# One transformer layer on eight cores: waits reordered in the first pass, and a head's last turns, its folding and its scores moved within the steps of the second

**Profile.** The page is one execution under the profiler, slowest core; times in us unless marked ns, Lnnn a source line. Parts: engine busy times, 40 slices in busy tenths (PEclk is TensorE's granted clock), DMA queues, the critical chain, the costliest instruction groups (busy, mean ns, idle before and its releaser), DMA issues.

```text
span 760.8 us, 11379 instructions; the slowest of 8 cores (755.1 to 760.8 us)
## 1 busy us (share of the span) xinstructions
PE 735.8 (97%) x4397; PEld 643.6 (85%) x4397; DVE 450.5 (59%) x720; ACT 398.3 (52%) x589; POOL 160.0 (21%) x201
## 2 busy tenths in 40 slices
PE   5999899999999989999999999998999999999998
PEld 4878799999999877788888888887789999988996
DVE  4788456666665674554655445465767667654531
ACT  4665444343533354765657575666544655544430
POOL 1012357525252301232231313131300000000000
PEclk9999899999999999999999999999999999999999
DMA  8975586464656496547608061525226577646511
GB/s 233 279 249 160 126 240 160 132 161 131 151 137 144 96 270 203 153 118 228 165 19 231 29 153 52 156 64 172 84 88 216 177 264 248 207 138 211 162 63 55
DMA packets 57829, 120.32 MB, mean 158 GB/s; under 512 B 4016, under 2 KB 32944, under 8 KB 55856
## 3 DMA queue, kind: packets, MB, share of 16 engines
q1 hardware_dynamic: 57776, 119.59, 54.8%
HBM read 104.83 MB, written 14.75 MB: 157 GB/s over the span
## 4 chain that ended last, share of the span: by engine, by line
PE 80%; DVE 7%; DMA 6%; issue 2%; POOL 2%; ACT 1%; SPq 1%; DVEq 0%; ACTq 0%
PE banks L116 18%; PE banks L118 18%; PE banks L117 18%; PE banks L1896 4%; PE banks L1895 4%; PE banks L1893 4%; PE banks L1794 2%; DVE w_lo L266 2%; PE banks L1808 2%; DMA r_spare<-in_weights 2%; PE banks L1815 2%; PE banks L535 2%; PE banks L1761 2%; PE banks L1782 1%; PE banks L1785 1%
## 5 line engine op out<-in xcount | busy, mean ns | idle before, releaser
L116 PE MATMUL banks<-w_hi,x_hi 128*128 128x512 f32 (+1 forms) x632 | 227.2, 359 | 0.2 <-DVE w_lo L266 0.2
L118 PE MATMUL banks<-w_hi,x_lo 128*128 128x512 f32 (+1 forms) x632 | 222.8, 353 | 0.0
L117 PE MATMUL banks<-w_lo,x_hi 128*128 128x512 f32 (+1 forms) x632 | 222.7, 352 | 0.0
L118 PEld LDWEIGHTS banks<-w_hi,x_lo 128*128 128x128 f32 x632 | 120.4, 191 | 17.3
L116 PEld LDWEIGHTS banks<-w_hi,x_hi 128*128 128x128 f32 x632 | 120.8, 191 | 16.0 <-issue 0.6
L117 PEld LDWEIGHTS banks<-w_lo,x_hi 128*128 128x128 f32 x632 | 120.8, 191 | 15.4
L261 DVE TENSOR_TENSOR w_lo<-raw,w_hi 128x1024 fp32r<-128x1024 f32 x48 | 56.9, 1221 | 21.6 <-ACT w_hi L246 21.4
L246 ACT CAST w_hi<-raw 128x1024 fp32r<-128x1024 f32 x48 | 48.2, 1048 | 23.1 <-DMA raw<-in_weights 12.2
L318 DVE TENSOR_TENSOR x_lo<-x_raw,x_hi 128x1024 fp32r<-128x1024 f32 (+1 forms) x34 | 46.5, 1369 | 9.4 <-ACT x_hi L313 9.3
L313 ACT CAST x_hi<-x_raw 128x1024 fp32r<-128x1024 f32 (+1 forms) x34 | 33.9, 997 | 30.0 <-PE banks L118 25.0
L251 ACT ACTIVATE w_hi<-raw,w 128x512 fp32r<-128x512 f32 x56 | 36.8, 718 | 18.1 <-DMA raw<-in_weights 14.0
(11 more groups left out here) (248 smaller groups left out, 1618.6 us busy)
## 6 DMA issues: line engine op xcount, KB each, us to landing
raw<-in_weights SPq DMA_DIRECT2D x100, 512.0 KB, 5.6
x_raw<-in_x_t SPq DMA_DIRECT2D x30, 512.0 KB, 6.4
p_x_tok<-in_x_tok SPq DMA_DIRECT2D x16, 512.0 KB, 7.4
keys<-p_turned SPq DMA_DIRECT2D x16, 512.0 KB, 4.2
a_cb<-gate_sums SPq DMA_DIRECT2D x8, 1024.0 KB, 6.7
kst<-keys SPq DMA_DIRECT2D x14, 512.0 KB, 6.8
values<-p_v_stage SPq DMA_DIRECT2D x16, 256.0 KB, 4.2
a_v_raw<-values SPq DMA_DIRECT2D x4, 1024.0 KB, 10.3
```

The source lines that it names most:

```text
L116: nc.tensor.matmul(out, l_hi, r_hi, start=first, stop=False)
L117: nc.tensor.matmul(out, l_hi, r_lo, start=False, stop=False)
L118: return nc.tensor.matmul(out, l_lo, r_hi, start=False, stop=last)
```

**Timings so far.**

| what | before |
|---|---|
| device time, two runs | 760.5 and 801.38 us (median 780.94) |
| profiled execution: its time / span of the slowest core | 762.51 / 760.8 us |
| spans of the 8 cores | 755.1 to 760.8 us |
| TensorE matmul busy | 735.8 us, 97% |
| VectorE / ScalarE / GpSimd busy | 59% / 52% / 21% |
| DMA | 120.32 MB, mean 158 GB/s |
| chain that ended last | PE 80%, DVE 7%, DMA 6%, POOL 2%, issue 2% |

**Reference program.**

```python
def reference(x, lower_bounds, norm1_w, w_in, ...):
    h = rms_norm(x, norm1_w[l])
    proj = jnp.einsum('bsd,dc->bsc', h, w_in[l])
    hq, hf, hi, hg, fq, fk, fv, ff = jnp.split(proj, SPLIT_POINTS, axis=-1)
    o_a = hgrn2_mixer(hq, hf, hi, hg, lbs[l], hgrn_norm_w[l])
    o_b = fox_mixer(fq, fk, fv, ff, fox_f_bias[l], q_norm_w[l], k_norm_w[l])
    mix = jnp.concatenate([o_a, o_b], axis=-1)
    x = x + jnp.einsum('bsc,cd->bsd', mix, w_out[l])
    h2 = rms_norm(x, norm2_w[l])
    u = jax.nn.relu(jnp.einsum('bsd,df->bsf', h2, w_up[l]))
    x = x + jnp.einsum('bsf,fd->bsd', u * u, w_down[l])

def hgrn2_mixer(q, f_pre, i_in, g, lb, norm_w):
    f = lb + (1.0 - lb) * jax.nn.sigmoid(f_pre)      # forget gate; key = 1 - f
    # S_t = diag(f_t) S_{t-1} + (1 - f_t) i_t^T ; o_t = S_t^T q_t
...
def fox_mixer(q, k, v, f_logit, f_bias, q_norm_w, k_norm_w):
    qh = rms_norm(heads(q), q_norm_w) * (FOX_HEAD_DIM ** -0.5)
    kh = rms_norm(heads(k), k_norm_w)
    c = jnp.cumsum(log_sigmoid(f_logit + f_bias), axis=-1)
    s = jnp.einsum('bhqd,bhkd->bhqk', qb, kh) + (cb[..., :, None] - c[..., None, :])
    p = jax.nn.softmax(jnp.where(mask, s, -jnp.inf), axis=-1)
    o = jnp.einsum('bhqk,bhkd->bhqd', p, vh)
```

**Change tried.** The first pass: the sigmoid of the own forget gates counts its bank free at once (`acc_free`) and no longer VectorE's product behind it; on VectorE the two `forget` calls go between and behind the weight cuts of FV, with `weigh_heads(FK, 0)` ahead of the last cut; GpSimd takes the root of key 0 ahead of the blanking of two tiles; TensorE turns key 0 right behind `job(FV, 0)`, and the gates' transposes stand in the middle of and behind `job(FV, 1)`. The second pass: in an odd step `turn(h, 4, 5)` goes behind the last half product, so just ahead of the next step's `gather`; in an even step the next head's scores 0 and 1 come first, then both halves of HF, then `values(h - 1, 4, 5)`; `fold(h - 1)` goes from the middle of the even step to the start of the odd one, and `copy_out` and `finish` follow it. In the first steps and in the last head some halves, cuts and projections change places, as the diff shows.

```diff
@@ -606,8 +606,8 @@
...
     x_tok_in = [sem(f"x_tok_in{k}") for k in range(OWN + 1)]
-    squared, sig_done, f_sig, f_step, weighed, head_sums, head_rstd, normed_done, turn_hi = (sem(n) for n in (
-        "squared_heads", "sig_done", "f_sig", "f_step", "weighed", "head_sums", "head_rstd", "normed_done", "turn_hi"))
+    squared, sig_done, f_step, weighed, head_sums, head_rstd, normed_done, turn_hi = (sem(n) for n in (
+        "squared_heads", "sig_done", "f_step", "weighed", "head_sums", "head_rstd", "normed_done", "turn_hi"))
     turn_ready, turn_out, g_step, gate_read = (sem(n) for n in ("turn_ready", "turn_out", "g_step", "gate_read"))
@@ -739,9 +739,9 @@
...
             rstd_of_heads(FQ, n)
+        rstd_of_heads(FK, 0)
         within.blank_levels(pool)
-        for n in range(OWN):
-            rstd_of_heads(FK, n)
+        rstd_of_heads(FK, 1)
         token_rstd(OWN)
@@ -817,17 +817,18 @@
...
         square_x(OWN)
-        sigmoid(HF0, 0, within.f_tok[:, 0], f_sig, 0)
-        sigmoid(HF0, 1, within.f_tok[:, 1], f_sig, 1)
+        for n in range(OWN):
+            act.wait_ge(c.acc_free, JOB[(HF0, n)])
+            sigmoid(HF0, n, within.f_tok[:, n], c.acc_free, n)
         act.wait_ge(c.dve_made, 9)
...
             square_heads(FK, n)
+        tiles.cut_hi(act, c, OWN)
+        copy_turn(TURNS)
         within.copy_turned(act, OWN)
-        copy_turn(TURNS)
-        tiles.cut_hi(act, c, OWN)
         within.copy_turned(act, OWN + 1)
@@ -882,9 +883,9 @@
...
             dst = within.f_tok[:, n]
-            dve.wait_ge(f_sig, n + 1)
-            nc.vector.tensor_tensor(dst, dst, c.one_less[:], ALU.mult).then_inc(c.acc_free, 1)
             dve.wait_ge(c.acc_free, JOB[(HF0, n)] + 1)
+            nc.vector.tensor_tensor(dst, dst, c.one_less[:], ALU.mult).then_inc(f_step, 1)
+            dve.wait_ge(f_step, 2 * n + 1)
             nc.vector.tensor_tensor(dst, dst, c.lb[:], ALU.add).then_inc(f_step, 1)
@@ -1001,19 +1002,21 @@
...
         low_turn(0)
-        forget(0)
-        forget(1)
         dve.wait_ge(ff_hi, 1)
         nc.vector.tensor_tensor(ff_lo_at, c.ff, ff_hi_at.bitcast(F32), ALU.subtract).then_inc(ff_ready, 1)
-        cut_lo(nc, dve, c, FV)
-        low_turn(1)
+        cut_lo(nc, dve, c, FV, (0, 1))
+        forget(0)
+        cut_lo(nc, dve, c, FV, (2,))
         weigh_heads(FK, 0)
+        cut_lo(nc, dve, c, FV, (3,))
         norm_heads(FK, 0)
         weigh_heads(FK, 1)
+        forget(1)
+        low_turn(1)
+        tiles.cut_lo(dve, OWN)
         norm_heads(FK, 1)
+        low_turn(TURNS)
         value(0)
-        tiles.cut_lo(dve, OWN)
-        low_turn(TURNS)
         value(1)
@@ -1101,10 +1104,12 @@
...
         job(FV, 0)
-        pe.wait_ge(f_step, OWN)
+        turn(TURNS)
+        job(FV, 1, range(DT // 2))
+        pe.wait_ge(f_step, 2)
         within.turn_tokens(pe, OWN)
-        turn(TURNS)
-        job(FV, 1)
+        job(FV, 1, range(DT // 2, DT))
+        pe.wait_ge(f_step, 4)
         within.turn_tokens(pe, OWN + 1)
@@ -1147,8 +1152,8 @@
...
 USES += [("mix", 0, 0), ("score", FH - 1, 0), ("score", FH - 1, 1), ("mix", 0, 1)] + [("score", FH - 1, r) for r in range(2, PIECES)]
-USES += [("turn", FH - 1, k) for k in range(4)] + [("mix", 0, 2)] + [("turn", FH - 1, k) for k in range(4, PIECES)]
-USES += [("mix", 0, 3), ("mix", 0, 4)] + [("quarter", 0, j) for j in range(len(QUARTERS))]
+USES += [("turn", FH - 1, k) for k in range(PIECES)]
+USES += [("mix", 0, j) for j in (2, 3, 4)] + [("quarter", 0, j) for j in range(len(QUARTERS))]
 USE = {use: i for i, use in enumerate(USES)}
@@ -1318,9 +1323,9 @@
...
         for s in range(EARLIER):
+            decayed_key(s - 1)
             if s % 2 == 0:
                 cut_values(s // 2)
-            decayed_key(s - 1)
             low_logs(s)
@@ -1417,39 +1422,40 @@
...
             h = s // 2
-            if 1 <= s < EARLIER - 1:
+            if 2 <= s < EARLIER - 1:
                 tiles.cut_hi(act, c, SECOND + s + 1)
...
                 if h >= 1:
-                    copy_out(h - 1)
                     forget(s)
...
                     total_of_between()
+                if h >= 1:
+                    copy_out(h - 1)
                 probs(h, 0)
...
                 probs(h, 1)
-                if s == 0:
-                    forget(1)
-                else:
+                if s > 0:
                     high_logs(s)
...
                 high_probs(h, 0, 1)
+                forget(s)
                 if s == 1:
+                    tiles.cut_hi(act, c, SECOND + 2)
                     exponent(0)
-                else:
-                    forget(s)
                 high_probs(h, 2, 3)
...
                     cut_hi(nc, act, c, OUT0, (0, 1))
+                    high_probs(h, 4, 5)
                 if s > 1:
...
                     cut_hi(nc, act, c, OUT0, (2,))
-                high_probs(h, 4, 5)
+                else:
+                    high_probs(h, 4, 5)
                 high_logs(s)
@@ -1464,11 +1470,11 @@
...
         high_probs(h, 0, 1)
+        high_probs(h, 2, 3)
         square_heads(1)
-        high_probs(h, 2, 3)
+        high_probs(h, 4, 5)
+        high_mix(2)
         cut_hi(nc, act, c, OUT1, (0,))
-        high_mix(2)
-        high_probs(h, 4, 5)
         cut_hi(nc, act, c, OUT1, (1,))
@@ -1641,49 +1647,47 @@
...
                 forget(s)
-                score(h, 2, 3)
-                finish(h - 1)
-                score(h, 4)
+                score(h, 2, 3, 4)
                 inputs(s)
...
             else:
-                if s == 1:
-                    tiles.cut_lo(dve, SECOND + 2)
+                if h >= 1:
+                    finish(h - 1)
                 low_probs(h, 0, 1)
...
                 forget(s)
+                if s == 1:
+                    tiles.cut_lo(dve, SECOND + 2)
                 low_probs(h, 2, 3)
...
                     cut_lo(nc, dve, c, OUT0, (0,))
+                if s == EARLIER - 1:
+                    low_probs(h, 4, 5)
                 inputs(s)
+                carry_total(s)
                 if s == EARLIER - 1:
-                    cut_lo(nc, dve, c, OUT0, (1,))
+                    cut_lo(nc, dve, c, OUT0, (1, 2))
                 else:
-                    carry_total(s)
-                low_probs(h, 4, 5)
-                if s == EARLIER - 1:
-                    carry_total(s)
-                    cut_lo(nc, dve, c, OUT0, (2,))
+                    low_probs(h, 4, 5)
         h = FH - 1
...
         low_mix(1)
-        score(h, 3)
+        score(h, 3, 4, 5)
+        newer_state()
         finish(h - 1)
-        score(h, 4, 5)
-        newer_state()
-        cut_lo(nc, dve, c, OUT0, (3,))
         low_probs(h, 0, 1)
         sum_heads(0)
+        cut_lo(nc, dve, c, OUT0, (3,))
+        low_probs(h, 2, 3)
         gated(0)
         sum_heads(1)
-        low_probs(h, 2, 3)
+        low_probs(h, 4, 5)
         low_mix(2)
+        gated(1)
         cut_lo(nc, dve, c, OUT1, (0,))
-        low_probs(h, 4, 5)
-        gated(1)
         cut_lo(nc, dve, c, OUT1, (1,))
@@ -1717,7 +1721,7 @@
...
     def _(pe):
-        def half(g, s, i):
+        def half(g, s, i, quarter=None):
 
@@ -1725,8 +1729,10 @@
...
                 ds = range(DT // 2) if i == 0 else range(DT // 2, DT)
+                if quarter is not None:
+                    ds = ds[quarter * (DT // 4):(quarter + 1) * (DT // 4)]
                 m = tiles.product(pe, c, acc[0 if g == HF else 1][:], g, SECOND + s, s == 0 and g == HF, ds)
-                if i == 1:
+                if ds[-1] == DT - 1:
                     m.then_inc(c.f_ready if g == HF else c.i_ready, 1)
@@ -1920,7 +1926,7 @@
...
             h = s // 2
-            if s > 2:
+            if s > 2 and s % 2 == 1:
                 half(HF, s, 0)
@@ -1929,8 +1935,9 @@
...
                 scores(0, 0, 1, 2)
-                half(HF, 1, 1)
+                half(HF, 1, 1, 0)
                 scores(0, 3, 4, 5)
+                half(HF, 1, 1, 1)
                 half(HI, 0, 1)
@@ -1940,21 +1947,23 @@
...
                 values(0, 2, 3)
+                half(HF, 2, 0)
                 turn(0, 4, 5)
-                half(HF, 2, 0)
             elif s % 2 == 0:
-                values(h - 1, 4, 5)
                 if s == BETWEEN + 1:
...
                 scores(h, 0, 1)
+                if s > 2:
+                    half(HF, s, 0)
                 half(HF, s, 1)
+                values(h - 1, 4, 5)
                 scores(h, 2, 3)
-                fold(h - 1)
                 half(HI, s, 0)
...
             else:
+                fold(h - 1)
                 turn(h, 0, 1)
@@ -1962,8 +1971,12 @@
...
                 sums(s - 1)
-                turn(h, 4, 5)
-                half(HI, s, 1)
+                if s == EARLIER - 1:
+                    turn(h, 4, 5)
+                    half(HI, s, 1)
+                else:
+                    half(HI, s, 1)
+                    turn(h, 4, 5)
         h = FH - 1
@@ -1979,19 +1992,20 @@
...
```

(11 more changed lines are left out.)

**Predicted.** TensorE was taken to set the end nearly everywhere, so only its idle time and the half clock behind it count. 6 + 1 + 3 - 1 = 9 us off 762.5 gives 753; against the lower timed run 752, range 745 to 761.

**Effect.** The kernel now needs 1.4% less time.

The changed kernel takes 749.3 us in the median, the kernel before 760.4 us (run again beside it). The ratio is 0.9863, with a 95% interval of 0.9846 to 0.988: 1.4% faster, 10.4 us by the ratio. In some executions two or more cores were granted a lower clock for a part of the time (in the profiled ones 0.81 for some 160 us from about 90 us on): such executions are left out of this ratio and of the times of the experiments, and such cores out of the table of stages, where a kernel so measured is marked *.

The account below looks back on a forecast made before the run.

Parts of the forecast that it names:

- the turn of key 0 in the first pass: TensorE's 3.7 us wait for normed key 0 falls to 0.7; 3 us of wait and 3 of clock, together 6 us won.
- the first steps of the second pass: Values 0 and 1: the shorter of two waits on a_pt_lo goes, 1.0 us won.
- the last step: TensorE's 2.2 us wait for low parts of turns 4 and 5 goes; 3.9 us with 1.7 of clock, counted as 3.
- the middle steps: No idle time to win; the bank of turn 4 is barely free in time, so 1 us charged for all heads.
- the half clock: After the key 0 wait, clock 0.50 for 4 us and 0.76 for 4; 3 us of work, nearly all won back.
- the last head: 1.75 us idle in 544 to 552; values 0 and 1 wait less, values 4 and 5 follow their turns sooner; counted nothing.
- The feared wait at values 4 and 5: Last head: values 4 and 5 follow their turns after one projection, set against the shrinking earlier wait; net gain counted nothing.
- the 23 us of waits at score 1: Rival: score 1 waits at six heads behind input, carry and low part of turn 4; 775 us; over 2% slower 0.06.

**Why the prediction was right, and where its terms were off.**

The prediction was 752 us, 9 us less, from three places where TensorE waited: the turn of key 0 in the first pass (6 us), the first steps of the second pass (1 us) and the last step (3 us), less 1 us for the middle steps. The kernel went from 760.4 to 749.3 us, ratio 0.9863.

**The main cause, and it held:** TensorE is busy 97% of the time, and the change closes waits in which it stood, and with the longest of them the half clock that came behind. With the first pass's orders alone the kernel took 757.2 us, with the second pass's alone 753.6, so of 10.4 us about 3 and 7 belong to them by these times (by stretches of TensorE's timeline 5.2 and 6.4; the times are medians of three runs each, of a kernel whose cores differ by 4 us).

**The first pass: the mechanism was right, 6 us predicted, 5.2 measured.** The prediction said that the root of key 0 on GpSimd came behind two blankings, and that with the root ahead, and VectorE weighing the key ahead of the last weight cut, the wait of 3.7 us would be 0.7. It is 0.6 to 0.8. In the kernel before, on core 1, the key is weighed by 75.8 us, and the root comes behind both blankings:

```profile
74.09 1.60 POOL L400 MEMSET r_ql<- 128x1792 f32 x1 [12.19 <-DVE w_lo L266]
75.62 1.59 POOL L401 MEMSET r_kl<- 128x1792 f32 x1
77.29 0.20 POOL L730 TENSOR_TENSOR p_qrs<-p_qss,eps_fd 128x8 f32<-128x8 f32 x1
77.57 1.64 POOL L732 TENSOR_TENSOR p_qrs<-p_qrs,neg_half 128x8 f32<-128x8 f32 x1
```

With the blankings put ahead of the root again, and all else changed, the stretch from the first query's turn to the levels took 61.5 us (before 61.1, changed 55.9), with a wait of 4.3 us and a granted clock of 0.50. With the root's new place alone it took 59.9. So the gain needs the root's place and the other engines' new orders, and it is a chain: weighing (VectorE), root (GpSimd), norm (VectorE), turn (TensorE). GpSimd's list in the changed kernel, core 4:

```profile
74.58 0.64 POOL L730 TENSOR_TENSOR p_qrs<-p_qss,eps_fd 128x8 f32<-128x8 f32 x1 [12.03 <-DVE p_qss L904]
75.30 2.02 POOL L732 TENSOR_TENSOR p_qrs<-p_qrs,neg_half 128x8 f32<-128x8 f32 x1
77.40 0.20 POOL L734 TENSOR_TENSOR p_qrs<-p_qrs,rstd 128x8 f32<-128x8 f32 x1
77.54 1.59 POOL L400 MEMSET r_ql<- 128x1792 f32 x1
```

The root is released by the weighing and no longer comes behind a blanking. (`[12.03 <-DVE p_qss]` reads: GpSimd sat idle for 12.03 us, until VectorE's weighing, which writes `p_qss`.)

That the wait left over came out at 0.7 us is luck. The prediction left it for the weighing of key 1; TensorE waits for key 0 itself, the end of the same chain. The last weight cut now runs beside the root, and the root takes 3.0 us from its first operation to its last where it took 2.2 before. The difference of 0.8 us is, by an estimate from these rows, all of the wait that is left.

**The half clock is the rest of that gain, and 3 us was its upper end.** Behind the 3.7 us wait the granted clock before was 0.50 for 4 us and 0.76 for 4 us on core 1, 3 us of work, with the clock at 1.2 of 2.4 GHz. That was priced from the slowest core. On core 3 it is half of this, (0.29 + 0.14) x 4 = 1.7 us:

```profile
80.00:84.00 4.00, 3.65 (x21) 3.47 (x22) 1.62 (x4) 1.53 (x2) 2.19 (x5) 0.71 0.02 4
84.00:88.00 4.00, 4.00 (x31) 4.00 (x31) 3.09 (x5) 0.00 (x0) 0.97 (x1) 0.86 0.00 1
```

Four cores are like core 1 (61.3 to 61.7 us from the first query's turn to the levels) and four like core 3 (60.6 to 60.8). After the change, with waits of up to 1.3 us, the clock is 1.00 there on all eight. The Trainium skill, "TensorE: Matmul & The Clock Gate", section "What's actually happening", says that "the default state is throttled, and activity releases the throttle"; the trace agrees, in that the clock fell at the wait or right behind it and rose again once TensorE had been working.

**The last step: 3 us predicted (3.9 with its clock in full), 1.9 measured. This term was too large.** The wait of 2.2 us for the low parts of turns 4 and 5 went as predicted, but the prediction didn't follow the work that was put behind them. With the last step's order alone, the stretch from the first transpose for the mix to the first up product took 47.1 us, before 49.0, and a new wait of 1.1 us stands for the low part of the logs. GpSimd, in the kernel before (core 0) and in the changed one:

```profile
528.67 1.48 POOL L1306 TENSOR_TENSOR a_lnf_lo<-a_lnf,a_lnf_hi 128x512 fp32r<-128x512 f32 x1 [4.13 <-ACT a_lnf_hi L1366]
...
521.08 2.59 POOL L1311 TENSOR_TENSOR a_lnf_lo<-a_lnf,a_lnf_hi 128x512 fp32r<-128x512 f32 x1 [0.84 <-ACT a_lnf_hi L1371]
```

The operation takes 1.3 us in the other steps and here 2.6, while VectorE cuts two weight pairs beside it (2.34 us from 520.20 on). At 1.3 us it would have ended ahead of TensorE's need. Before, it ran beside the last 0.3 us of one such cut and took 1.48. That the cuts are what stretched it is argued from these lengths; no run took them away.

Of the half clock behind the old wait the prediction worked out 1.7 us, from the slowest core, and counted 0.8. In the profile before, the same wait of 2.2 us was followed by a lower clock on four of the eight cores. The stretch around it on core 0 and on core 1:

```profile
524.00:532.00 8.00, 5.75 (x50) 5.03 (x49) 6.72 (x11) 3.39 (x8) 2.37 (x3) 1.00 0.44 130
...
524.00:532.00 8.00, 5.75 (x39) 4.92 (x38) 5.38 (x8) 5.04 (x8) 1.65 (x2) 0.86 0.40 129
```

Both cores were idle for the same 2.25 us in it, and only core 1 shows a lower clock behind. From the mix to the first up product that is 48.3 us on core 0 and 49.6 on core 1. So the last step's order is worth 1.2 us on a core whose clock didn't fall, 2.2 of old wait less 1.1 of new, and 2.6 on one where it did. That is 1.4 us of clock on half of the cores, near the 0.8 us counted, but only by luck: with only the first pass changed, the same wait was followed by half clock on seven of the eight cores. What the sum lacked is the new wait of 1.1 us.

**The last head: predicted nothing, measured 2.5 us. This step was wrong.** The prediction put the 1.75 us wait down to values 0 and 1 and expected a new wait at values 4 and 5 in its place. The trace of before had it at values 2 and 3 of the last head: VectorE's low parts of turns 2 and 3 stood in its list behind the gating of the recurrence's output, and that waited for a root on GpSimd.

```profile
548.86 1.13 DVE L1594 SCALAR_TENSOR_TENSOR a_mix<-banks,a_rec_rstd,g_own 128x128 f32<-128x128 f32 x4 [1.40 <-POOL a_rec_rstd L1313]
549.90 0.67 DVE L1585 TENSOR_REDUCE a_rec_ss<-a_junk 128x4 f32<-128x512 f32 x1
550.50 1.28 DVE L1538 TENSOR_TENSOR a_pt_lo<-banks,a_pt_hi 128x512 fp32r<-128x512 f32 x2
```

The change takes the low parts ahead of the gating, and TensorE has one projection ahead of values 2 and 3 and one ahead of values 4 and 5:

```profile
537.47 1.29 DVE L1544 TENSOR_TENSOR a_pt_lo<-banks,a_pt_hi 128x512 fp32r<-128x512 f32 x2 [0.55 <-ACT a_pt_hi L1384]
538.68 1.12 DVE L1600 SCALAR_TENSOR_TENSOR a_mix<-banks,a_rec_rstd,g_own 128x128 f32<-128x128 f32 x4
```

VectorE no longer idles for GpSimd there, the 1.75 us and a further 0.5 us for the mix's low part are gone, and 0.3 us are left. The feared wait at values 4 and 5 didn't come. From the mix to the first up product it takes 49.0 us before, 47.1 with the last step's order alone and 44.6 with the whole change; the last 2.5 us are what the prediction left out. Of these, 2.0 us are idle time of TensorE (3.4 us in that stretch with the last step's order alone, 1.4 with the whole change); in the other 0.4 to 0.5 us TensorE is busy, the same 280 matmuls taking 43.6 and 43.1 us. No run had the last head's order alone.

**The first steps and the middle: 1 us won and 1 us lost predicted, 1.4 and 0.6 us won measured.** With the middle steps in the old order and all else changed, the stretch from score 0 to the mix took 227.3 us, changed 226.7, before 228.7. The 1.4 us are the two waits of the first steps: 0.9 us for `a_pt_lo`, as predicted, and 0.5 us for ScalarE's probabilities, which it didn't name. In the middle steps neither trace has a wait on TensorE; the bank of turn 4, for which 1 us was charged, was free in time, and the 23 us of waits at score 1 that were feared didn't come. Of the 0.6 us that the new order does save there, 0.1 us is idle time; otherwise the same 1288 matmuls are busy for 227.1 us in the old order and 226.6 in the new. Why they take less in the new order is not shown.

So the sum was near (9 against 10.4) because errors cancel in part: the first pass and the last step were counted 1.9 us too high together, the last head, the middle and the first steps 4.5 us too low. By these stretches the change is worth 11.6 us, and the median of the eight cores' spans fell by 11.3 us. The device time, which goes by the slowest core, says 10.4; the slowest core is set by waits for late weights as well, which differ from core to core, and the gap is not worked out further.

**What to carry to other kernels.**

When one engine is busy 97% of the time, list its waits by the instruction that ended each, and read from the releasing engine's timeline what stood in its list ahead of that instruction, idle time included: two blankings ahead of a root, on an engine that had just sat idle for 12 us, were the find here, and the 1.40 us in which VectorE sat ahead of a gating were the one missed. A wait is closed only when every engine of its chain is reordered (GpSimd's order alone gained 1.2 us, the other engines' alone nothing, all together 5.2), and what is moved back has its own reader, which has to be followed as well. Price the clock behind a wait from all cores, not from the slowest. Reordering steps in which the bound engine has no wait is worth little: 0.6 of the 10.4 us.

**What the runs showed of the hardware.**

- The half clock behind a wait is not sure for one of middle length. Waits of 3.7 us and more at the turn of key 0 were followed by it on all 32 cores of the four kernels that have them (0.50 for 4 us on core 1 of the kernel before, 0.71 on core 3); the 2.2 us wait of the last step on 16 of 24 cores of three kernels; the 1.75 us wait of the last head on 3 of 32; the 1.1 us wait for the low logs on none of 40.
- GpSimd's tensor-tensor operations take longer beside some of VectorE's: the low part of the logs 2.59 us for 1.28 beside two weight cuts and 1.48 beside the last 0.3 us of one, the power of the root 2.02 us for 1.64 and the addition ahead of it 0.64 for 0.20 beside the weight cuts of FV. Beside VectorE's low part of a turn, which reads one of its two inputs from a PSUM bank, the low logs take 1.28 to 1.30 us as they do alone. The Trainium skill, "GPSIMD Engine Reference", section "1. Specifications", has their SBUF interfaces as shared with VectorE, with contention when VectorE reads two inputs there; the cuts do, and the trace agrees.
